# Projection chunks in another order, and the first head's transposes between the last chunk's units

**Profile.** The page is one execution under the profiler, slowest core; times in us unless marked ns, Lnnn a source line. Parts: engine busy times, 40 slices in busy tenths (PEclk is TensorE's granted clock), DMA queues, the critical chain, the costliest instruction groups (busy, mean ns, idle before and its releaser), DMA issues.

```text
span 1810.0 us, 29717 instructions
## 1 busy us (share of the span) xinstructions
PE 1616.5 (89%) x10786; PEld 1514.5 (84%) x10786; DVE 873.3 (48%) x1998; ACT 679.2 (38%) x1777; POOL 576.2 (32%) x715
## 2 busy tenths in 40 slices
PE   4696869899948889887699799999999999999998
PEld 3594669899847777775499699999999999999998
DVE  1904877877857888886521722312313303313214
ACT  4414647757427777874312421021121111111111
POOL 2344145624654343312112052142132232232310
PEclk7798989999979999998799999999999999999999
DMA  7700023353323121103530121111111111111002
GB/s 256 252 24 6 24 89 106 104 186 110 107 83 113 59 94 53 42 8 110 214 118 13 47 84 38 42 46 46 46 46 46 46 46 37 56 46 35 12 1 97
DMA packets 138045, 135.30 MB, mean 75 GB/s; under 512 B 7229, under 2 KB 126957, under 8 KB 137302
## 3 DMA queue, kind: packets, MB, share of 16 engines
q1 hardware_dynamic: 111190, 106.43, 18.4%
q10 hardware_dynamic: 25104, 24.64, 4.2%
q0 software_dynamic: 1648, 2.89, 0.5%
HBM read 115.29 MB, written 27.04 MB: 79 GB/s over the span
## 4 chain that ended last, share of the span: by engine, by line
PE 48%; DVE 2%; ACT 1%; DMA 1%; POOL 0%; issue 0%; DVEq 0%; SPq 0%; ACTq 0%
PE bank L2385 28%; PE wide L2401 14%; PE bank L2364 5%; PE wide L2348 1%; DVE xn L2616 0%; DVE alo L2626 0%; DVE rstd L2600 0%; DMA out_y_p<-yn 0%; DMA ow<-in_w_out 0%; ACT ahi L2501 0%; POOL owl L2532 0%; DVE yn L2670 0%; ACT gwh L2459 0%; PE bank L2425 0%; ACT L2473 0%; ACT L2491 0%
## 5 line engine op out<-in xcount | busy, mean ns | idle before, releaser
L2637 DVE TENSOR_TENSOR hf<-bank,sg 128x352 f32<-128x352 f32 x66 | 34.6, 525 | 464.6 <-PE bank L2385 455.4
L2546 POOL TENSOR_TENSOR hlo<-hf,hhi 128x352 fp32r<-128x352 f32 x66 | 62.6, 949 | 504.9 <-ACT hhi L2475 504.9
L2385 PE MATMUL bank<-ahi,gwh 128*128 128x352 f32 x1056 | 196.5, 328 | 11.2 <-DVE hf L2637 6.6
L2650 DVE SCALAR_TENSOR_TENSOR x<-wide,modT,x 128x352 f32<-128x352 f32 (+1 forms) x264 | 151.3, 573 | 96.8 <-PE wide L2401 96.8
L2385 PE MATMUL bank<-ahi,gwl 128*128 128x352 f32 x1056 | 194.1, 326 | 0.0
L2385 PE MATMUL bank<-alo,gwh 128*128 128x352 f32 x1056 | 192.2, 324 | 2.0 <-DVE alo L2626 2.0
L2385 PEld LDWEIGHTS bank<-ahi,gwh 128*128 128x128 f32 x1056 | 176.3, 190 | 14.1 <-DVE hf L2637 6.9
L2385 PEld LDWEIGHTS bank<-alo,gwh 128*128 128x128 f32 x1056 | 174.4, 189 | 2.7 <-DVE alo L2626 2.7
L2385 PEld LDWEIGHTS bank<-ahi,gwl 128*128 128x128 f32 x1056 | 176.6, 191 | 0.0
L2401 PE MATMUL wide<-hlo,dwh 128*128 128x352 f32 x528 | 171.3, 325 | 0.0
L2401 PE MATMUL wide<-hhi,dwl 128*128 128x352 f32 x528 | 170.4, 323 | 0.0
(11 more groups left out here) (347 smaller groups left out, 3473.1 us busy)
## 6 DMA issues: line engine op xcount, KB each, us to landing
gw<-in_w_gate_up SPq DMA_DIRECT2D x44, 512.0 KB, 4.9
raw<-in_w_ada ACTq DMA_DIRECT2D x14, 1024.0 KB, 8.6
dw<-in_w_down SPq DMA_DIRECT2D x22, 512.0 KB, 3.5
raw<-in_w_ada SPq DMA_DIRECT2D x10, 1024.0 KB, 7.5
raw<-in_w_in ACTq DMA_DIRECT2D x8, 1024.0 KB, 5.8
scr_x<-xT SPq DMA_DIRECT2D x1, 4224.0 KB, 18.3
xnat<-in_x_prompt SPq DMA_DIRECT2D x8, 512.0 KB, 5.3
scr_q<-ubuf SPq DMA_DIRECT2D x32, 128.0 KB
```

Source lines behind the costliest of these rows:

```text
L2385: mm = pe.matmul(pb[2 * s + side][:, 0:THIRD], a[r][:, k, side, :], b[:, k, third(th)], start=(p == 0 and k == 0), stop=(p == 2 and k == K ...
L2546: pool.tensor_tensor(hlo[:, r, third(th)], hf[:, (3 * r + th) % 2, :], hhi[:, r, third(th)].bitcast(F32), ALU.subtract).then_inc(h_lo, 1)
L2637: v.tensor_tensor(hf[:, s, :], pb[2 * s + 1][:, 0:THIRD], sg[:, s, :], ALU.mult).then_inc(h_mul, 1)
L2650: ins = v.scalar_tensor_tensor(out=x1[:, d, cols], in0=src[:, 0:n], scalar=modT[:, 40 + d, 0:1], in1=x1[:, d, cols], op0=ALU.mult, op1=ALU ...
```

**Old kernel.**

- median of 3 runs: 1811.48 us (1810.57 to 1812.22)
- the profiled execution: time, span: 1811.48 us, 1810.0 us
- granted clock, mean: 0.953
- busy: PE, DVE, ACT, POOL: 1616.5, 873.3, 679.2, 576.2 us
- late chunks, from and to: about 262 to 515 us
- turning of the first head: 528.5 to 535.3 us
- first scores of the attention: 536.24 us

**Task.**

```python
qa, ka, va, qb, kb, vb, iq, ik, iw = split_proj(xn @ w_in)
qa = rope(rms_norm(qa.reshape(N, S, H_A, HEAD_DIM), q_norm_a), pos)
ka = rope(rms_norm(ka.reshape(N, S, H_A, HEAD_DIM), k_norm_a), pos)
va = va.reshape(N, S, H_A, HEAD_DIM)
qb = rope(rms_norm(qb.reshape(N, S, H_B, HEAD_DIM), q_norm_b), pos)
kb = rope(rms_norm(kb.reshape(N, S, KVH_B, HEAD_DIM), k_norm_b), pos)
...
res = [dilated_prompt(qa, ka, va, win, dil) for win, dil in PATTERNS]
oa = combine_patterns([r[0] for r in res], [r[1] for r in res])
ob = sparse_prompt(qb, kb, vb, iq, ik, iw)
```

**Patch.** The order of the nine late chunks goes from qa qa ka ka va va qb qb kv to qa qa ka ka kv qb qb va va (adaLN weight chunks still stand between them). The first head is split two units earlier in the last chunk (at unit 4), its three pairs of transposes follow the matmuls of units 6, 7 and 8 of that chunk instead of the end of the front, and ScalarE's copies go with them. In the attention the high part of the first head's values is made on ScalarE at step 3 instead of ahead of step 0.

```diff
@@ -303,8 +303,8 @@
 
 
     CH = [("iq", IQ, 256), ("iq", IQ + 256, 256), ("ik", PROJ - P, P)]
-    LATE = [("qa", QA, 256), ("qa", QA + 256, 256), ("ka", KA, 256), ("ka", KA + 256, 256), ("va", VA, 256),
-            ("va", VA + 256, 256), ("qb", QB, 256), ("qb", QB + 256, 256), ("kv", KB, 256)]
+    LATE = [("qa", QA, 256), ("qa", QA + 256, 256), ("ka", KA, 256), ("ka", KA + 256, 256), ("kv", KB, 256),
+            ("qb", QB, 256), ("qb", QB + 256, 256), ("va", VA, 256), ("va", VA + 256, 256)]
     ada_at = 2 * D // WCH
     adas = [("ada", a * WCH, WCH) for a in range(6 * D // WCH)]
     order = adas[:ada_at] + CH
@@ -334,6 +334,8 @@
     x_bank = [(bank[2], bank[3]), (wide[0][:, 0:512], wide[0][:, 512:1024])]
 
     LOAD_AT = 7
+    FIRST_SPLIT_AT = 4
+    FIRST_TURN_AT = 6
     EARLY_SPLIT = 2
     SPLIT_AT = 4
 
@@ -640,10 +642,23 @@
                     mm.then_inc(unit_mm, 1)
                     if t < len(turns):
                         ada_turn(turns[t])
+                    if u >= len(units) - (NTILE + 1) + FIRST_TURN_AT:
+                        turn_first_head(t - FIRST_TURN_AT)
                     if u == NIDX:
                         sample_scores()
                     elif u == NIDX + 2:
                         sample_sums()
+
+            def turn_first_head(y):
+                src = (S["qst"], S["kst"], S["lst"])[y]
+                pe.wait_ge(S["q_lo"] if y == 0 else S["k_lo"], 1)
+                for half in range(2):
+                    if y:
+                        pe.wait_ge(S["dve_out"] if half else S["act_out"], y)
+                    for j in range(4):
+                        mm = pe.transpose(bank[2 + half][:, j * P:(j + 1) * P],
+                                          src[:, 4 * half + j].rearrange("p a d -> p (a d)").bitcast(F32), ident[:])
+                    mm.then_inc(S["filled"], 1)
 
             def turn_pages(r):
                 pe.wait_ge(pg_in, 32 * NSEQ)
@@ -773,19 +788,6 @@
                     turns = []
             for a in turns:
                 ada_turn(a)
-            for x in range(6):
-                src = (S["qst"], S["kst"], S["lst"])[x // 2]
-                if x < 2:
-                    pe.wait_ge(S["q_lo"], 1)
-                else:
-                    pe.wait_ge(S["k_lo"], 1)
-                if x >= 2:
-                    pe.wait_ge(S["dve_out"] if x % 2 else S["act_out"], x // 2)
-                for j in range(4):
-                    mm = pe.transpose(bank[2 + x % 2][:, j * P:(j + 1) * P],
-                                      src[:, 4 * (x % 2) + j].rearrange("p a d -> p (a d)").bitcast(F32), ident[:])
-                mm.then_inc(S["filled"], 1)
-
         @block.scalar
         def _(act):
             def turned(t):
@@ -995,7 +997,12 @@
                             ada_bias(turns.pop(0))
                         for q in tallies_after.get(u - NIDX, ()):
                             tally_wide(q)
-                        if u == len(units) - 3:
+                        if u >= len(units) - (NTILE + 1) + FIRST_TURN_AT:
+                            y = t - FIRST_TURN_AT
+                            act.wait_ge(S["filled"], 2 * y + 1)
+                            act.activation((S["qS"], S["kH"], S["kL"])[y][0][:, 0:512], bank[2][:],
+                                           ACT.Copy).then_inc(S["act_out"], 1)
+                        if u == len(units) - (NTILE + 1) + FIRST_SPLIT_AT:
                             act.wait_ge(S["q_in"][0], 16)
                             act.activation(S["qst"][:, :, 0, :], S["qn"][0][:, :, 0:HD], ACT.Copy).then_inc(S["q_hi"], 1)
                             act.wait_ge(S["kv_in"][0], 16)
@@ -1010,10 +1017,6 @@
             root(len(units) - 1)
             for a in turns:
                 ada_bias(a)
-            for x in (0, 2, 4):
-                act.wait_ge(S["filled"], x + 1)
-                act.activation((S["qS"], S["kH"], S["kL"])[x // 2][0][:, 0:512], bank[2][:],
-                               ACT.Copy).then_inc(S["act_out"], 1)
 
         @block.gpsimd
         def _(pool):
@@ -1433,9 +1436,9 @@
             scale(len(units) - 1)
             assert not steps
             joined()
-            for x in (1, 3, 5):
-                v.wait_ge(S["filled"], x + 1)
-                v.tensor_copy((S["qS"], S["kH"], S["kL"])[x // 2][0][:, 512:1024], bank[3][:]
+            for y in range(3):
+                v.wait_ge(S["filled"], 2 * y + 2)
+                v.tensor_copy((S["qS"], S["kH"], S["kL"])[y][0][:, 512:1024], bank[3][:]
                               ).then_inc(S["dve_out"], 1)
 
 
@@ -1868,9 +1871,10 @@
                 e.activation(dst[r][:, 512 * half:512 * half + 512], bank[fbank[x]][:], ACT.Copy).then_inc(act_out, 1)
 
             act.wait_ge(zeroed, 1)
-            high_v(0)
             for n in range(LAST):
                 h, i = divmod(n, NTILE)
+                if n == 3:
+                    high_v(0)
                 if 1 <= n <= NSTEP:
                     m = n - 1
                     act.wait_ge(s_max, m + 1)
```

**Forecast.** TensorE was taken as bound by the copy, scale, rotate and store chain fed from its own output. Gains of about 8 and 14 us, less 1 and 1 to 2, were summed as 20 to 21 us: 1791 us, range 1783 to 1801.

**After the run.** The edit hardly moved the run time (-0.4%).

The changed kernel takes 1807.2 us (median of 8 runs, 1803.06 to 1808.2) against 1811.95 us of the kernel before (8 runs beside it): ratio 0.996, 95% interval 0.9948 to 0.9971. It is faster: the interval stands for 5 to 9 us, the medians lie 4.75 us apart, and neither is near the 20 to 21 us of the forecast. The profiled execution spans 1803.9 us against 1810.0.

What follows compares the result with a forecast made beforehand.

Steps and rivals of the forecast that it cites:

- 14: Between last projection and first scores: of 21.1 us, about 2 us of turning and a 5 us tail stay, 14 us gained.
- VectorE [...] may come late to its half of the copies: Last two chunks: selections need nearly all of VectorE's time, so its half of the copies may be late; 1 to 2 us lost.
- go straight on into the attention: End of projection: TensorE continues without standing, so nearly all of the 20 to 21 us gain is on the path.
- The gaps inside the projection: Late projection chunks: values last put long search steps beside units needing no scaling; about 8 us of gaps taken back.
- less 1 us for the middle chunks: Normalized units moved to the middle of the projection cost little; 1 us allowed.
- 29.95 of 30 us busy: Normalized chunk in the middle of the old kernel: TensorE's busy time, taken as showing such units cost little there.
- a tail of about 5 us: End of the block: third batch, copy, eight small stores and block change remain, about 5 us.
- The turning between the units: First head's transposes in the last chunk: two batches, about 2 us at full clock, counted within the 14 us gain.
- The later copy of the first head's values: Attention start: first exponentials go earlier, but second head's queries still queue on GpSimd behind low values; nothing counted.
- The prediction's rival: Middle chunks' stores and selections stall TensorE more, late value load delays attention: 1817 us; chance of slower 0.03.

**Why the prediction was wrong.**

The forecast was 1791 us (1783 to 1801), a gain of 20 to 21 us; measured were 1807.2 us against 1811.95. The direction was right, the size wasn't. (The forecast's own terms, 8 less 1, 14, and less 1 to 2, add up to 19 to 20 us.)

**What was gained.** In the old kernel TensorE stood 13.40 us at the end of the projection, until GpSimd had rotated the last units and split the first head. With the values last that wait is gone, and from the last projection matmul to the first scores it takes 4.77 us and not 21.15. But the last projection matmul now ends at 526.80 us and not at 515.09. Of the 16.4 us gained, 11.7 are lost again, and the first scores come 4.67 us earlier.

**The main cause of the missing gain: the first head's transposes were placed in TensorE's program ahead of the last projection unit, and half of the keys' transposes need a bank that VectorE has to copy out first, while VectorE was busy with its key selections until 521.18 us.** TensorE stood for 9.98 us, with the last projection unit behind it, and that unit took 1 us longer afterwards (3.92 against 2.95 us). With both halves copied by ScalarE and nothing else changed, that wait was gone and the kernel took 1797.06 us, 10.1 us less. With VectorE's largest selection left out, the wait was 2.84 us and the time 1798.7 us.

The prediction named this wait ("VectorE [...] may come late to its half of the copies") and gave it 1 to 2 us. That term was mis-sized: the wait cost about 10. The prediction reckoned that the selections fill nearly all of the last two chunks. They need 40.1 us (481.11 to 521.18), and they didn't begin with those chunks, at 457.7, but when the first of them was nearly over:

```profile
465.81 0.38 ACT L851 ACTIVATE ubuf<-wide 128x256 f32<-128x256 f32 x1 [5.80 <-DMA scr_q<-ubuf]
...
468.79 0.22 DVE L1347 TENSOR_TENSOR nok<-cnt,kc 128x7 uint32<-128x7 f32 x1 [1.83 <-ACT tally L968]
...
481.11 0.61 DVE L1386 TENSOR_SCALAR_CACHE_REDUCE selG<-sco,flag 128x384 f32<-128x384 f32 x1
```

VectorE's search step at 468.79 had waited for a count of ScalarE's. ScalarE made it from 466.49 on, and ahead of it had stood 5.80 us for a buffer of the last query chunk that was still to be stored. In the old kernel the same step came at 461.28, the first selection at 473.86 and the end of the last at 517.88, 3.3 us earlier than now; it delayed nothing there, as the turning began at 528.50. The Trainium skill (PSUM — Partial Sum Buffer, Engine vs sequencer instructions) states that the queues of ScalarE, VectorE and GpSimd are strictly first in, first out and that matmuls start in program order. The trace agrees: VectorE's copy of a bank filled by 508.7 waited its turn until 521.21, and TensorE's projection matmuls, which needed nothing from VectorE, waited behind the transposes.

The same selections bound the forecast from another side. It had TensorE go straight on into the attention, which for a gain of 20 to 21 us means first scores near 516 us. But the block ends only when every engine is through, and even with all copies on ScalarE TensorE stood 6.14 us more, until the selections had ended at 520.35; the first scores came at 521.54. Those 5 to 6 us are about what still parts 1797.06 us from the forecast's 1791; no run tests it.

**The gaps inside the projection.** The prediction took back 8 us, since the long selections would no longer stand between normalized (query and key) units, less 1 us for the middle chunks. That step failed too. With the turning back behind the last chunk, so that no transposes count in it, the last projection unit ended at 514.62 us, 0.5 us earlier than before (515.09); counted from the matmul where the chunks resume in each trace (264.47 and 263.15) it is 1.8 us. The waits for full buffers did go (3.6 us), but most weight waits were not a matter of the long selections: they stand at the head of chunks that follow a normalized one, where GpSimd's 4.5 us subtraction comes behind its rotations. (Not each of them waits: the first chunk behind the mixed key and value chunk had 0.18 us in the new kernel, the last query chunk none in the old.) With the values last, seven chunks follow normalized ones and not six, and these waits rose from 9.1 to 11.1 us. The row the prediction relied on for the middle, 29.95 of 30 us busy, was of a normalized chunk whose weights had been split during a value chunk; with another normalized chunk ahead of it, 26.69 of 30 us were busy in that stretch. Splitting the weights two units earlier, in the kernel with all copies on ScalarE, took 11.7 us of weight waits away, but 13.9 us of waits on ScalarE came in their place and the kernel got 5 us slower (1802.11 against 1797.06 us). This points to the chain of copying, scaling, rotating and storing as what sets the pace; that wasn't shown by itself, and which link of it counts most stays open.

**The end of the block.** Right: a tail of about 5 us was forecast from the last projection matmul to the first scores, and 4.77 us were measured (526.80 to 531.57). With the new order and early split but the turning at the end, the kernel took 1804.17 us and its first scores came 10.1 us earlier than in the old kernel. How much of that is the order and how much the split two units earlier, no run tells.

**The turning between the units.** Hiding two of three batches of transposes was counted as part of that gain. With the turning put back behind the last chunk, the first scores came 5.4 us earlier (526.17 against 531.57), and the time was 1804.17 against 1807.2 us, with overlapping intervals (0.9938 to 0.9972 and 0.9948 to 0.9971). By the traces the interleaving cost time as long as VectorE's copy was part of it. With the copies on ScalarE TensorE had no wait at it; what it earns there wasn't measured.

**The later copy of the first head's values.** Right: counted as nothing. With that copy put back ahead of the attention's first step, the kernel took 1806.25 us, within the scatter, though the first exponential then came 5.52 us behind the first scores and not 2.41.

**The prediction's rival,** a slower kernel by stalls in the middle and late loads of values, didn't come. Stalls in the middle did, of 3.31 and 2.52 us, in place of others elsewhere.

**What to carry to other kernels.**

Before work is placed between the units of a busy engine, each wait in it has to be checked against the whole program of the engine that ends it, up to that point: when does that engine start its last long job, not only how long is the job. And where all engines meet at a block's end, the forecast has to carry the end of each of them, not of the busiest alone. Here the half that went to an engine with a backlog was better given to one that stood idle, though that one did both halves in turn. And a row of full occupancy says what a stage costs behind its present predecessor; if the change moves the predecessor, look at a place in the trace where the new pair stands already.

**What was not expected of the hardware.**

An operation of VectorE on two numbers in each partition took 3.94 us. The timeline of the changed kernel while GpSimd subtracted weights in SBUF (475.51 to 480.12):

```profile
475.51 4.61 POOL L1033 TENSOR_TENSOR wlo<-raw,whi 128x2048 fp32r<-128x2048 f32 x1 [6.52 <-ACT whi L827]
...
476.19 3.94 DVE L1371 TENSOR_TENSOR kc<-cnt,kp 128x2 f32<-128x2 f32 x1
```

In the old kernel, with no such neighbour, the same operation took 0.15 us. The early split of the first head did the same on the path that counted:

```profile
503.06 2.59 POOL L1121 TENSOR_TENSOR qst<-qn,qst 128x512 fp32r<-128x512 f32 x1 [22.94 <-ACT qst L1007]
...
504.60 2.00 DVE L1394 SCALAR_TENSOR_TENSOR sig<-sig,kp,selE 128x896 f32<-128x896 f32 x1
...
505.62 3.23 POOL L1124 TENSOR_TENSOR lst<-kn,kst 128x1024 fp32r<-128x1024 f32 x1
...
506.64 3.16 DVE L1397 SCALAR_TENSOR_TENSOR sig<-selG,sig 128x896 f32<-128x896 f32 x1
```

Two steps of VectorE's selection of 896 columns took 2.00 and 3.16 us, against 1.15 and 1.09 us in the old kernel, 2.9 us more ahead of the copy that TensorE waited for. GpSimd's two operations were longer too, 2.59 and 3.23 us against 1.26 and 2.35 in the old kernel. No run moved the split alone, so what the early split cost in all isn't measured. Nor is such a meeting new with the change: in the old kernel VectorE's write of a 128x384 mask took 4.55 us (from 477.40) beside GpSimd's 4.83 us subtraction (from 476.92), where the next mask, of 128x512, took 0.43. The Trainium skill (SBUF — State Buffer, Summary: rules for kernel authors) states that when VectorE has two SBUF inputs and GpSimd's operation reads SBUF, the later one to issue is blocked until the first has finished. The trace agrees: the small operation ends where GpSimd's ends, 480.13 against 480.12 us, and the two larger ones end 0.95 us behind GpSimd's two (506.60 and 509.80 against 505.65 and 508.85), about the time that they need alone.

Behind the 9.98 us wait, TensorE's next unit took 3.92 us, where the unit ahead of the wait took 2.95; the granted clock was 0.72 over the one and 1.00 over the other, and 0.50 (1.2 GHz) from 515 to 524.5 us.
